# VectorE's order in two places of a decoder step: decayed scores ahead of the preceding tile's normalising, and a tile's scaling ahead of a bias sum

### What is the reference?

```python
def rms_norm(x, gain):
    y = x32 * lax.rsqrt(jnp.mean(x32 * x32, axis=-1, keepdims=True) + NORM_EPS)
    return y * gain

scores = einsum('bnihd,bnjhd->bnhij', qc, kc) * decay_in          # per chunk
o_inner = einsum('bnhij,bnjhe->bnihe', scores, vc)
cross = einsum('bihd,bhde->bihe', qn * q_dec, S)
S = S * c_dec + einsum('bjhd,bjhe->bhde', kn * k_dec, vn)
o = o_inner + cross
o = o * lax.rsqrt(jnp.mean(o * o, axis=-1, keepdims=True) + NORM_EPS) * silu(g)
```

### What was edited?

In the first block, VectorE scales tile 2 (`front(2)`) before it waits for the bias product and adds the mask. In retention, the normalising of a tile becomes a function and moves behind the decayed scores of the next tile; that of the last tile stays at the end of the head. Nothing is added or removed.

```diff
                 front(1)
-                dve.wait_ge(bias_mm, 1)
-                dve.tensor_tensor(ch.skew_rows[:], bias_bank(0)[0:HEADS, 0:SKEW], tb.mask[:], ALU.add).then_inc(bias_sum, 1)
                 for t in range(1, NT):
                     if t + 1 < NT:
                         front(t + 1)
+                    if t == 1:
+                        dve.wait_ge(bias_mm, 1)
+                        dve.tensor_tensor(ch.skew_rows[:], bias_bank(0)[0:HEADS, 0:SKEW], tb.mask[:], ALU.add).then_inc(bias_sum, 1)
                     back(t)
...
+                def normalize(t):
+                    m = rows_of(t)
+                    n = h * NT + t + 1
+                    dve.wait_ge(ss_mm, n)
+                    dve.tensor_scalar(rstd[:, 0:m], banks[6][:, 0:m], 1.0 / DV, EPS, ALU.mult, ALU.add).then_inc(ms_done, 1)
+                    dve.wait_ge(root_done, n)
+                    dve.reciprocal(rstd[:, 0:m], rstd[:, 0:m]).then_inc(rstd_done, 1)
+                    dve.wait_ge(rstd_done, n)
+                    dve.wait_ge(og_done, n)
+                    dve.tensor_tensor(ret[:, ds(h * DVT, DVT), t * P:t * P + m], og[:, :, 0:m], ...
...
                     dve.wait_ge(s_mm, n)
                     dve.tensor_tensor(sT[0:m, 0:m], banks[3][0:m, 0:m], ...
+                    if t:
+                        normalize(t - 1)
                     if t + 2 < NT:
                         products(t + 2)
...
-                    dve.wait_ge(ss_mm, n)
-                    dve.tensor_scalar(rstd[:, 0:m], ...
...
+                normalize(NT - 1)
```

More of the change, by code:

```diff
@@ L1413, in products @@
                     ins.then_inc(rot_a, 1)
+                def normalize(t):
[7 more added lines that the diff above has]
+                    dve.wait_ge(og_done, n)
+                    dve.tensor_tensor(ret[:, ds(h * DVT, DVT), t * P:t * P + m], og[:, :, 0:m],
+                                      rstd[:, 0:m].rearrange("p (o i) -> p o i", o=1).broadcast_to([P, DVT, m]), ALU.mult).then_inc(r_done, 1)
                 products(0)
```

### Where does the old version spend its time?

One profiled execution on the slowest core, in us unless ns is written; L12 is line 12 of the kernel. 1 busy time (PEld: TensorE's weight loads), 2 busy tenths in 40 slices (PEclk: granted clock), 3 DMA queues, 4 the chain that ended last, 5 costly groups with the idle time before them and its releaser, 6 DMA issues. The chain is left out here.

```text
span 1906.3 us, 29204 instructions
## 1 busy us (share of the span) xinstructions
PE 1814.7 (95%) x9988; PEld 1561.1 (82%) x9988; DVE 1144.9 (60%) x1912; ACT 859.0 (45%) x1530; POOL 460.4 (24%) x490
## 2 busy tenths in 40 slices
PE   7989996999999999999998999968999999999997
PEld 5878884999999878788887998857888888888883
DVE  4257666211111243534435555669999999999985
ACT  4245555221111222222213132346877777787773
POOL 3012222000000131313132111232465333333320
PEclk9999998999999999989998999989999999999998
DMA  6212211222222303021021453339999999999987
GB/s 194 75 34 53 56 23 49 86 67 78 78 67 68 97 23 91 22 69 44 25 67 52 134 192 127 113 141 381 385 388 386 383 386 383 385 386 390 385 342 284
DMA packets 176952, 333.13 MB, mean 175 GB/s; under 512 B 36704, under 2 KB 105856, under 8 KB 175792
## 3 DMA queue, kind: packets, MB, share of 16 engines
q1 hardware_dynamic: 154912, 278.07, 40.4%
q0 software_dynamic: 21296, 53.26, 8.1%
q10 hardware_dynamic: 672, 0.85, 0.4%
HBM read 304.11 MB, written 46.35 MB: 184 GB/s over the span
## 5 line engine op out<-in xcount | busy, mean ns | idle before, releaser
L2612 POOL DMA_INDIRECT y_d<-e_y,e_idxs x32 | 135.1, 4223 | 219.2 <-DVE e_y L2716 198.9
L2687 DVE TENSOR_TENSOR e_Lg<-e_rawg,e_Hg 128x1024 fp32r<-128x1024 f32 x128 | 148.2, 1219 | 7.2 <-ACT e_Hg L2636 6.9
L2687 DVE TENSOR_TENSOR e_Lu<-e_rawu,e_Hu 128x1024 fp32r<-128x1024 f32 x128 | 147.8, 1214 | 0.0
L2687 DVE TENSOR_TENSOR e_Ld<-e_rawd,e_Hd 128x1024 fp32r<-128x1024 f32 x124 | 143.2, 1213 | 0.0
L2636 ACT ACTIVATE e_Hg<-e_rawg 128x1024 fp32r<-128x1024 f32 x128 | 124.9, 1050 | 7.4 <-DMA e_rawg<-in_w_gate 7.4
L152 PE MATMUL bank<-r_wH,xH 128*128 128x512 f32 (+1 forms) x288 | 119.2, 414 | 2.1 <-DVE r_gs L1377 2.1
L2636 ACT ACTIVATE e_Hd<-e_rawd 128x1024 fp32r<-128x1024 f32 x124 | 121.1, 1049 | 0.0
L2636 ACT ACTIVATE e_Hu<-e_rawu 128x1024 fp32r<-128x1024 f32 x124 | 121.0, 1059 | 0.0
L1084 DVE TENSOR_TENSOR b_wL<-raw,b_wH 128x1024 fp32r<-128x1024 f32 x24 | 29.2, 1221 | 148.8 <-ACT b_wH L1055 148.8
L154 PE MATMUL bank<-r_wH,xL 128*128 128x512 f32 (+1 forms) x288 | 114.2, 396 | 0.0
L153 PE MATMUL bank<-r_wL,xH 128*128 128x512 f32 (+1 forms) x288 | 113.6, 394 | 0.0
(11 more groups left out here) (425 smaller groups left out, 4692.2 us busy)
## 6 DMA issues: line engine op xcount, KB each, us to landing
e_rawg<-in_w_gate SPq DMA_DIRECT2D x128, 512.0 KB
e_rawu<-in_w_up SPq DMA_DIRECT2D x128, 512.0 KB
e_rawd<-in_w_down SPq DMA_DIRECT2D x124, 512.0 KB
raw<-in_w_in SPq DMA_DIRECT2D x51, 512.0 KB, 4.1
c_Y<-y_d SPq DMA_DIRECT2D x8, 1024.0 KB, 13.6
gate_t<-b_gr_s POOLq DMA_DIRECT2D x8, 528.0 KB, 3.0
m_t<-b_m_s POOLq DMA_DIRECT2D x8, 528.0 KB
m_gate<-gate_t POOLq DMA_DIRECT2D x8, 528.0 KB, 4.1
```

Of the source, the lines that this page charges most:

```text
L2612: pool.indirect_dma_start(out=ch.y_d, out_offset=bass.IndirectOffsetOnAxis(ap=idx[:, e % IDX, 1:2], axis=0), in_=y[:], in_offset=None, bou ...
L2687: dve.tensor_tensor(L[kind][:, q], raw[kind][:, q], H[kind][:, q].bitcast(F32), ALU.subtract).then_inc(w_lo[kind], 1)
```

### What were the times without the change?

| | |
|---|---|
| median of 3 runs | 1905.66 us (1904.01 to 1908.6) |
| the profiled execution | 1908.25 us, of which the profile's span is 1906.3 us |
| TensorE matmuls busy | 1814.7 us, 95% of the span |
| VectorE, ScalarE, GpSimd busy | 1144.9, 859.0, 460.4 us |
| mean granted TensorE clock | 0.971 of full speed |

### What happened to the run time?

The kernel now needs 0.74% less time.

The changed kernel took 1893.47 us (median of 4 runs, 1890.19 to 1896.96) against 1907.13 us for the kernel before in the same measurement (4 runs, 1904.01 to 1909.64): 13.7 us less, a ratio of 0.9926 with a 95% interval of 0.9902 to 0.9951. The profiled execution took 1896.96 us, with a span of 1895.0 us. Measured once more beside the experiments, the changed kernel gave 1890.38 against 1906.45 us, 0.9918 (0.9895 to 0.9941).

What follows compares the result with a forecast made beforehand. TensorE, busy for 95% of the span, was taken as the bound, with stalls behind VectorE. Terms 2.0 + 0.8 + 5.4 + 2.5 + 3.2 + 1.9 = 15.8 us gave 1891 us, between 1892.5 (profiled) and 1889.9 (median); range 1884 to 1898.

Steps and rivals of the forecast that it cites:

- First block: Tile 2 scaled ahead of the bias sum: 2.0 us of TensorE's stall and 0.8 us of clock gained.
- Tiles 1 to 6: Retention tiles with a projection: TensorE gains nothing, and normalising about 0.5 us later costs nothing.
- The cover named for it: VectorE's 1.10 us of idle time ahead of the rotation's products in tiles 1 to 6 hides the later normalising.
- Tile 7 of heads 0 to 2, stalls: TensorE's wait for the decayed scores falls from 2.33 to about 0.5 us, 5.4 us over three heads.
- Last head: Waits in tiles 7 and 8 fall to about 0.5 us each, 3.2 us; with clock 5.1, between 3.2 and 7.0.
- the upper bound: Last head, all of its slow stretch fast: VectorE would bound it, and the third merge step comes 7.0 us sooner.
- The clock: Shorter stalls leave TensorE's clock up: 0.8 us in the first block, 2.5 behind tile 7, 1.9 in the last head.
- The term of 2.5: Clock behind tile 7 of heads 0 to 2: 2.5 us come back if the shorter stall leaves the clock up.
- the last head's 1.9: Clock at the last head's end: 1.9 us gained, since a slow stretch there likely remains in part.
- The sum: Whole kernel: all waits and clock terms together, 15.8 us, to end at 1891 us.
- the waits alone: Rival: stalls go but the clock gives nothing back, 10.6 us gained, about 1896 us; chance 0.20.
- A gain taken back by the experts' weights: Rival: weights' DMAs pace the expert stage, leaving about 1904 us; chance 0.09 together with nothing done.

Runs made afterwards that it cites:

- e1: The kernel before with only the first block's half of the change: 1905.74 us against 1908.24, 0.9978.
- e4: The kernel before with the new retention order only in tiles 1 to 6, old order in tiles 7 and 8: 1907.99 us, 0.9993 against the kernel before.
- e7: The changed kernel with two reciprocals of 0.95 us put between decayed scores and normalising in tiles 1 to 6: 1891.2 us in one run.
- e2: The kernel before with only the retention half of the change: 1894.05 us against 1908.24, 0.9917.
- e3: The changed kernel with the normalising ahead of the decayed scores again in tiles 1 to 6: 1893.61 us, 0.9914 against the kernel before.
- e5: The changed kernel measured again, unaltered: 1890.38 us against 1906.45 for the kernel before, 0.9918.
- e6: The changed kernel with the bias sum moved behind tile 1's low part in the first block: 1889.45 us in one run.

### Why was the prediction right?

- **First block.** 2.0 us of stall and 0.8 of clock, 2.8 together, were forecast; the interval to attention shrank by 3.05 (e1). Of these, 2.13 lie between the bias product and the first projection (26.84 - 22.06 against 24.45 - 21.80), and 0.9 behind it. The low part of tile 1 is late next, as worked out, and the granted clock is 1.00 from 20 to 107 us.
- **Tiles 1 to 6.** Nothing was forecast and nothing came (e4). The cover named for it, 1.10 us of idle time, was not the whole of it: e7 used that time up, the products came 0.8 us later, and no stall appeared.
- **Tile 7 of heads 0 to 2, stalls.** 2.33 to about 0.5 us was forecast, 0.46 came; 1.9 instead of 1.8 us a head.
- **Last head.** 2.15 and 2.08 us fell to 0.38 and 0.27. From tile 7's scores to the third merge step it took 1039.39 - 1017.98 = 21.41 us before and 1026.14 - 1010.89 = 15.25 after, 6.2 us less, where 5.1 were forecast between 3.2 and 7.0. VectorE's low parts have become the bound for a moment, as the upper bound assumed: TensorE waits 0.46 us for them.
- **The clock.** This was the uncertain term, and here the agreement is partly luck. The slow stretches behind tile 7 did go, as forecast. From tile 7's to tile 8's decayed product heads 0 to 2 take 11.6 to 11.8 us in seven of nine cases with the old order (before, e1, e4) and 10.3 in the other two, and 10.3 in all twelve with the new one (after, e2, e3, e5). What the forecast didn't have is the other direction: the slow stretch that goes with the small products with the sampled states in tile 8 is long more often with the new order, some 7 us in eleven of twelve cases against five of nine. The stretches of head 2 show it (length, busy by engine, clock, DMA share, GB/s; before, then after):

```profile
930.00:940.00 10.00, 10.00 (x61) 9.39 (x61) 2.08 (x8) 1.70 (x4) 0.88 (x2) 0.83 0.04 13
922.00:932.00 10.00, 10.00 (x49) 9.43 (x49) 0.99 (x5) 1.18 (x4) 0.89 (x2) 0.66 0.04 13
```

  In heads 0 and 2 of the change's first profile that costs 1.6 and 2.0 us between tile 8's scores and the next tile 7's. Over heads 0 to 2 that profile is 4.9 us shorter than the one before, less than the 5.6 us of its stalls alone, so the clock took 0.7 there where 2.5 were to come back. By the means of all seven profiles it is 7.3 us, 1.7 more than the stalls. The term of 2.5 was too large, and the last head's 1.9 too small: there the means differ by 5.8 us, 2.3 more than the 3.6 us of stalls.
- **The sum.** From the first decayed product to the third merge step the three profiles with the old tail take 381.8, 384.8 and 384.7 us, the four with the new one (after, e2, e3, e5) 370.8, 369.3, 371.8 and 370.4: means 383.7 and 370.6, 13.2 us less (13.0 forecast: 5.4 + 2.5 + 3.2 + 1.9); e6 and e7, with the change's last two tiles, take 371.2 and 372.1. Of the 13.2, 9.2 are stalls, which leaves 4.0 for the clock where 2.5 + 1.9 = 4.4 had been taken. With the 3.05 of the first block that is 16.2, against 15.8 forecast and 13.7 and 16.1 measured in the two comparisons. The first of these ended at 1893.47 us, where 1891 was forecast.

The rivals: the waits alone (10.6 us) lie below both measured differences, but the interval of the first, 9.3 to 18.7 us, holds them as well; that of the second, 11.3 to 20.0, doesn't, and even the closest two of the seven profiles with the old and the new order lie 10.0 us apart in retention, 12.9 with the first block. A gain taken back by the experts' weights did not happen, since the lead of 13.3 us is there when the expert stage begins, and the 2.6 us it then loses are not tied to the order. From its first transposition to the final sum that stage takes 587.8 us before and 590.3 after, but 587.8 in e1, 590.1 in e4 and 587.4 in e5.

What stays open is why the clock falls where it does: behind tile 7 the slow stretch goes with the stall, in seven of nine cases with it and in none of twelve without, but in tile 8 and at the end of the last head no run held the stalls fixed and moved the slow stretches alone. The Trainium skill's page "TensorE: Matmul & The Clock Gate", Part 1, says that the number of slow products differs from run to run; the 18.8 to 29.3 us in attention agree.

### What carries over to other kernels?

A stall that ends on one engine's order is found by comparing the tiles where other work covers it with those where the cover has run out: here 24 of 36 tiles were indifferent, and the stalls stood in five, tile 7 of each head and tile 8 of the last. When a chain of small steps with a wait inside (a root on another engine) and a single instruction that the busiest engine needs are both ready, the single instruction goes first. Intervals inside the trace, between two instructions of the engine that bounds, told 3 us apart to 0.2 us in the first block, where whole times scatter by 5 to 10. They do so only where the clock doesn't vary: over retention the same interval scatters by 2.5 to 3 us within one order.

### What did the runs show of the hardware?

GpSimd's addition of tile 8's squares (32 columns) took 1.10 us in the row of the last head above, 1.35 in e5, 0.79 in e6 and 0.49 in e2, where before it took 0.25. Each time it began while VectorE was writing a low part from two operands, and it ended about 0.1 us after VectorE did (1021.68 against 1019.14 + 2.42 = 1021.56); in e3 and e7, where it began after VectorE had ended, it took 0.25 us again. The Trainium skill, "SBUF — State Buffer", section "SBUF: two separate sides", says that a VectorE instruction with two SBUF inputs and a GpSimd one that reads SBUF share a port pair, which one of them holds for a whole instruction while the other waits. These rows agree. It cost nothing measurable here, because TensorE, in the merge's first step, sums these squares only at 1023.32, but the change moved the two instructions together.
